# Gate product of each half level split around the masked product in the RWKV-7 doubling of a fused decoder step

**Profile.** The page is one execution under the profiler, slowest core; times in us unless marked ns, Lnnn a source line. Parts: engine busy times, 40 slices in busy tenths (PEclk is TensorE's granted clock), DMA queues, the critical chain, the costliest instruction groups (busy, mean ns, idle before and its releaser), DMA issues.

```text
span 2157.2 us, 43951 instructions
## 1 busy us (share of the span) xinstructions
PE 2085.7 (97%) x18951; PEld 1617.1 (75%) x18951; DVE 1201.7 (56%) x1763; ACT 532.3 (25%) x1044; POOL 607.1 (28%) x620
## 2 busy tenths in 40 slices
PE   6999999998999999999899998999999999999998
PEld 4666777677668767767666787888888888888887
DVE  5887445362463353354335657777773267777545
ACT  3222232333243233143220003222220023333001
POOL 2550234114315204204200000755500445444000
PEclk8999999999999999999999999999999999999999
DMA  8410243403303203212256222111122411111302
GB/s 291 137 45 2 80 158 116 114 6 97 90 11 101 81 21 95 67 41 66 81 171 200 90 80 79 40 41 41 46 76 80 139 41 41 42 41 53 117 30 81
DMA packets 132204, 174.25 MB, mean 81 GB/s; under 512 B 21916, under 2 KB 95937, under 8 KB 131995
## 3 DMA queue, kind: packets, MB, share of 16 engines
q1 hardware_dynamic: 114048, 145.26, 21.2%
q10 hardware_dynamic: 17964, 26.17, 3.3%
HBM read 138.83 MB, written 32.59 MB: 79 GB/s over the span
## 4 chain that ended last, share of the span: by engine, by line
PE 92%; DVE 2%; issue 2%; ACT 2%; SPq 1%; DMA 1%; ACTq 0%; DVEq 0%
PE ps L1160 91%; PE ps L1164 1%; SPq L662 1%; DVE arena L2850 1%; DVE Y L2847 0%; DMA gates<-arena 0%; ACT arena L2290 0%; ACT hT L2654 0%; SPq L679 0%; DVE arena L2847 0%; DMA arena<-in_state_s_dram 0%; DVE arena L3458 0%; ACT L2301 0%; DMA hT<-gates 0%; ACT arena L2303 0%
## 5 line engine op out<-in xcount | busy, mean ns | idle before, releaser
L1160 PE MATMUL ps<-hT,W 128*128 128x264 f32 (+1 forms) x2728 | 728.4, 420 | 8.1 <-ACT arena L2290 3.5
L1160 PEld LDWEIGHTS ps<-hT,W 128*128 128x128 f32 x2728 | 513.7, 191 | 184.0 <-issue 15.3
L1160 PE MATMUL ps<-arena 64*64 64x64 f32 (+9 forms) x9456 | 507.9, 251 | 20.3 <-issue 19.1
L1160 PEld LDWEIGHTS ps<-arena 64*64 64x64 f32 (+4 forms) x9456 | 394.4, 140 | 131.9 <-issue 68.1
L1160 PE MATMUL ps<-arena,W 128*128 128x264 f32 x1440 | 346.4, 390 | 1.2 <-issue 1.2
L1160 PEld LDWEIGHTS ps<-arena,W 128*128 128x128 f32 x1440 | 271.8, 191 | 50.2 <-issue 3.0
L2290 ACT ACTIVATE arena<-ps 128x264 f32<-128x264 f32 (+6 forms) x322 | 150.3, 484 | 545.2 <-PE ps L1160 445.0
L1160 PE MATMUL ps<-Y,W 128*128 128x352 f32 (+1 forms) x736 | 201.6, 429 | 2.9 <-DVE arena L2847 2.4
L2847 DVE TENSOR_TENSOR arena<-arena 128x1056 f32<-128x1056 f32 (+6 forms) x162 | 153.5, 947 | 60.7 <-PE ps L1160 29.8
L2847 DVE TENSOR_TENSOR Y<-Y,ps 128x528 f32<-128x528 f32 (+1 forms) x158 | 94.8, 600 | 161.6 <-PE ps L1160 148.8
L1160 PEld LDWEIGHTS ps<-Y,W 128*128 128x128 f32 x736 | 139.4, 191 | 56.0 <-DVE arena L2847 2.9
(11 more groups left out here) (337 smaller groups left out, 2020.9 us busy)
## 6 DMA issues: line engine op xcount, KB each, us to landing
W<-in_w_in_dram SPq DMA_DIRECT2D x25, 1024.0 KB, 6.0
W<-in_w_up_dram SPq DMA_DIRECT2D x22, 1024.0 KB, 6.7
W<-in_w_ada_dram SPq DMA_DIRECT2D x8, 2048.0 KB, 10.6
gates<-arena ACTq DMA_DIRECT2D x48, 264.0 KB
arena<-xres SPq DMA_DIRECT2D x22, 528.0 KB, 4.7
arena<-gates SPq DMA_DIRECT2D x21, 528.0 KB, 3.7
xres<-arena ACTq DMA_DIRECT2D x16, 528.0 KB, 4.2
W<-in_w_ada_dram SPq DMA_DIRECT2D x32, 256.0 KB, 2.7
```

What stands on the lines that cost most here:

```text
L1160: return nc.tensor.matmul(out, lhsT, rhs, start=start, stop=stop, skip_group_check=True)
```

**Starting point.**

| what | value |
|---|---|
| median of 3 executions | 2150.98 us (2149.9 to 2158.97) |
| profiled execution: time, span of the profile | 2159.14 us, 2157.2 us |
| TensorE: matmul (PE), weight load (PEld) | busy 97%, 75% of the span |
| VectorE (DVE), ScalarE (ACT), GpSimd (POOL) | busy 56%, 25%, 28% |
| mean granted TensorE clock | 0.992 of full speed |
| chain that ended last | PE 92%, of it 91% on the helper line of all matmuls |

**Reference program.**

```python
h = modulate(h_res, p['g_mix'], sh1, sc1)
z = h @ p['w_in']
u_a, p_b, q_c, f_c, i_c, og_c, gate_logits = jnp.split(z, IN_SPLITS, axis=-1)
...
# rwkv7_mixer, per head
def step(s, inp):
    r_t, w_t, k_t, v_t, a_t, b_t = inp
    sa = jnp.einsum('nhvk,nhk->nhv', s, a_t)
    s = (s * w_t[:, :, None, :] + sa[..., None] * b_t[:, :, None, :]
         + v_t[..., None] * k_t[:, :, None, :])
    return s, jnp.einsum('nhvk,nhk->nhv', s, r_t)
...
gates = jax.nn.sigmoid(gate_logits).reshape(n, l, N_BRANCH, D_MODEL)
```

**Modification.** In seven of the eight half levels of each head pair the four steps of the gate product become two steps, `yy`, and two steps. The eighth keeps its order. No operation is added or removed.

```diff
                         if l == last - 1 and s:
                             pe.wait_ge(sem("cs_ready"), 2)
                             ada_rows(8 + j, 7)
+                            yy(l + 1, s)
                         else:
-                            gate_steps(4)
-                        yy(l + 1, s)
+                            gate_steps(2)
+                            yy(l + 1, s)
+                            gate_steps(2)
                         xt_turned(l, s)
                 gate_steps(4)
                 zt(last, 0)
```

**After the run.** New time over old: 1.0059, so slower.

The split kernel is slower: ratio to the kernel before 1.0059, 95% interval 1.0044 to 1.0074. The medians are 2167.05 us (11 executions) and 2155.52 us (11). Single executions of the split lie between 2157.57 us, at a mean granted clock of 0.996, and 2172.18 us, at 0.988. The profiled executions took 2165.2 us (span 2163.2) against 2159.14 us (span 2157.2), at the same mean granted clock, 0.992. I had forecast 2157.5 us with a range to 2165.

A forecast was written before the change was run, and what follows sets the result against it. The prediction took TensorE, busy 97% of the span, to bound the kernel. From 2151 us it added 9.5 us for wait and switches and took off 3 us for gaps: about 2157.5 us, range 2149 to 2165.

The forecast's parts named there:

- the switch: On TensorE, one more switch between small and large products per half level: some 0.16 us a round, 28 rounds, 4.5 us.
- The wait: Masked product held for VectorE's addition into X: about 0.25 us in five of seven half levels, four head pairs, 5 us.
- the gaps: TensorE gaps that no wait explains, after runs of small products; shorter runs may shrink some, 3 us taken back.
- a change within half a per cent: Whole kernel: time within 0.5% of before, chance 0.63, against 0.07 faster and 0.30 slower by over 0.5%.
- The strongest way to the other side: Shorter small-product runs end one gap per head pair, 7.7 us, while switches overlap and X arrives in time: 2144 us.

**Why the prediction was wrong.**

The cause of the slowdown is the one that I named, a wait and a switch on TensorE's path, but the forecast came out at half its size: +6.5 us (1.0030) against a ratio of 1.0059 (1.0044 to 1.0074). What failed are the sizes of the terms, that of the switch first: 4.5 us forecast and 9.5 us measured. The wait was put at 5 us and came to some 8, the gaps that end were put at 3 us and came to 8.7. The forecast gave the best chance to a change within half a per cent; the measured ratio lies just above that, with an interval on both sides of the line.

**The main cause.** A half level is one step of the doubling over eight chunks; in seven of the eight half levels of each of four head pairs, the two halves of the gate product with the masked product (`yy`) between them cost more than the undivided order did. Such a half level went from 3.55 to 4.22 us. Of these 0.67 us, some 0.33 us are a wait of the masked product for VectorE's addition into X, which it reads, since half a gate product no longer covers it: with that addition moved ahead of the copy of the transpose, and TensorE's order that of the split, the half level fell to 3.96 us and the ratio from 1.0059 to 1.0022. The other 0.34 us are the second change between 64x64 and 128x128 products: with three steps ahead and one behind there was no wait left, and the half level was 3.89 us. Over the kernel that makes some 8 us of waiting and 9.5 us of switching, by the traces 17.7 us, and 16.8 us when the four undivided half levels, each 0.2 us shorter, are counted in. Against this, 8.7 us of gaps went.

**The switch, the term that was mis-sized most.** I took 0.16 us a round, 4.5 us in all, from the differences between the starts of small groups in the undivided half level. Those came out as read: with the cut, the masked product takes 0.11 us more and the transpose 0.04 us. What this working missed is that a gate product cut in two pays the fixed part of its time twice: 1.09 + 1.09 = 2.18 us in place of 1.98. Measured by itself the round is 0.34 us, 9.5 us in all. The Trainium skill, TensorEngine Tiling (Array Packing), section Key Properties, says that a change of the tiling mode drains TensorE. The trace agrees in so far as one more pair of changes costs the same for a cut in two and two (0.41 us less 0.06 us of wait) and for one in three and one (0.34 us); that the cost is a drain, no run shows.

**The wait, too small as well, with two errors that partly cancel.** I said 0.25 us in five of seven half levels, 5 us. It is 0.33 us in six of seven, some 8 us; the first of the seven waits 0.06 us. The hand-over from VectorE to TensorE takes 0.26 us (the addition ends at 1016.11, the product starts at 1016.37), not the 0.1 us that I allowed; on the other hand half a gate product covers 1.09 us and not 0.99. The Trainium skill, Perfetto Trace Analysis, section Summary: the profiler window per engine type, says that the propagation of a semaphore lies outside the records of both engines. The trace agrees with that in the bare 0.26 us between the two records; how much of it is propagation, no run shows.

**The gaps, right in sign and too small, for a reason that was mostly wrong.** I took back 3 us for gaps with no recorded wait, holding that shorter runs of small products would end them. In the head pairs they fell from 24.6 and 21.5 us (two traces of the kernel before) to 13.6 and 15.2 (two of the split), 8.7 us in the mean. But when the undivided order was only slowed to 4.28 us a half level by delaying X, with its runs of small products as long as ever, the gaps inside the doubling fell from 10.2 and 8.2 us to 3.0 us. So it is the pace for the most part. What TensorE lacks in the gaps is instructions: all 105 of them in seven profiled executions end at a boundary between blocks of 256 of its instructions, 1.2 to 1.6 us after a transfer of 16,384 bytes on the instruction queue has landed. The undivided doubling goes through a block in as little as 3.9 us, the split in 4.5 us. The split in three and one, at 4.2 us a block, also kept few of these gaps, and with 9.5 us of switches it measured 1.0007 (0.9993 to 1.0021), no difference.

**The strongest way to the other side.** It was that the gaps end while switches overlap and X arrives in time, 2144 us (2151 less 7.7 is 2143.3). The gaps did shrink, by more than the 7.7 us that I had put on them, but neither condition held: the switches did not overlap at all, and X came late.

**The absolute time.** I started from 2151 us, the median of three executions; with 23 the kernel before has 2156.8 us. This 5.8 us is nearly as large as my forecast of the change. From 2156.8 us the forecast change of 6.5 us leads to 2163.3 us, inside the range, and the 8.1 us that the terms come to as measured (16.8 less 8.7) to 2164.9; the measured 2167.05 lies outside of it (2165). The ratio is the fair measure, and there too the forecast was low.

**Open.** In the undivided doubling the next transfer starts 0.6 to 4.3 us after TensorE began a block; what sets this is not shown, nor why the gaps vary from one execution to the next. Of the measured difference 12.7 us (9.5 to 16.0), two profiled executions of each kernel show 6.0 us at equal clocks (0.992) and 6.1 us where the kernel before had the lower clock (0.989 against 0.993); how the rest divides between the clock, the gaps and terms not seen is not shown.

**What to carry to other kernels.**

Before a filler product is cut to spread it over two waits, price the wait that it covered from the last writer (its end plus the hand-over, here 0.26 us), and price the cut itself by the whole round, the cut product and the small ones on both sides, here 0.34 us for one more pair of changes between 64x64 and 128x128 products. Where TensorE has gaps that no wait explains, see whether they stand at block boundaries of its instructions, right after transfers of the instruction queue. If so, added work is partly paid by them: 9.5 us of switches measured as 1.5 us (-1.5 to 4.5), so a count of added instruction time overstates a loss there. That a count of removed time would overstate a gain follows from this, but was not measured.

**What the runs showed of the hardware that was not expected.**

Gaps of TensorE with no recorded wait stand before the same instructions in two executions of one program and change in length (1.93 and 1.11 us, 2.81 and 2.54 us). All 105 in the head pairs of seven profiled executions lie at a boundary between blocks of 256 TensorE instructions and end 1.2 to 1.6 us after a 16,384-byte transfer of the instruction queue has landed. About two thirds of those inside the doubling vanish (10.2 and 8.2 us to 3.0) when TensorE is slowed from 3.55 to 4.28 us per half level by waiting alone. A gate product takes 0.44 us a step and 0.21 us once for each piece, so cut into two and two or three and one steps it costs the same 0.20 us more than the whole.
